# The output projection's groups between a head's scores and its products with the values

**Profile.** One profiled execution on the slowest core, in us unless ns is written; L12 is line 12 of the kernel. 1 busy time (PEld: TensorE's weight loads), 2 busy tenths in 40 slices (PEclk: granted clock), 3 DMA queues, 4 the chain that ended last, 5 costly groups with the idle time before them and its releaser, 6 DMA issues. The chain is left out here.

```text
span 1829.0 us, 21825 instructions
## 1 busy us (share of the span) xinstructions
PE 1729.6 (95%) x8477; PEld 1329.6 (73%) x8477; DVE 699.1 (38%) x1429; ACT 564.6 (31%) x924; POOL 343.2 (19%) x413
## 2 busy tenths in 40 slices
PE   3699999999979999997999999999999978999998
PEld 0699998677856666665668888888788865778776
DVE  1654542211114444443443434735552105544342
ACT  2321111111124434443440223425222124444432
POOL 1311111100002223222232124504201100110000
PEclk8799999999989999998999999999999989999999
DMA  9065454452245655554663311232323535332200
GB/s 336 24 228 182 137 168 175 151 184 75 83 156 178 204 162 191 171 177 164 204 214 124 104 46 35 95 130 76 103 82 124 177 104 166 124 108 76 70 24 35
DMA packets 122567, 245.40 MB, mean 134 GB/s; under 512 B 15445, under 2 KB 50417, under 8 KB 121442
## 3 DMA queue, kind: packets, MB, share of 16 engines
q1 hardware_dynamic: 101202, 176.13, 30.1%
q0 software_dynamic: 21264, 67.88, 9.6%
HBM read 170.95 MB, written 73.02 MB: 133 GB/s over the span
## 5 line engine op out<-in xcount | busy, mean ns | idle before, releaser
L1055 PE MATMUL trunk_ps<-w_hi,hT_hi 128*128 128x512 f32 x1008 | 411.7, 408 | 12.3 <-PEq L133 12.3
L1055 PE MATMUL trunk_ps<-w_hi,hT_lo 128*128 128x512 f32 x1008 | 402.0, 399 | 0.0
L1055 PE MATMUL trunk_ps<-w_lo,hT_hi 128*128 128x512 f32 x1008 | 398.3, 395 | 0.0
L1055 PEld LDWEIGHTS trunk_ps<-w_hi,hT_hi 128*128 128x128 f32 x1008 | 190.0, 189 | 72.3 <-issue 30.3
L1055 PEld LDWEIGHTS trunk_ps<-w_lo,hT_hi 128*128 128x128 f32 x1008 | 190.2, 189 | 49.5 <-issue 5.0
L1055 PEld LDWEIGHTS trunk_ps<-w_hi,hT_lo 128*128 128x128 f32 x1008 | 189.9, 188 | 44.6
L207 DVE TENSOR_TENSOR w_lo<-w_raw,w_hi 128x1024 fp32r<-128x1024 f32 x80 | 101.7, 1273 | 295.5 <-ACT w_hi L195 290.3
L539 PE MATMUL in_ps_o<-hT_hi,w_hi 128*128 128x384 f32 x384 | 131.5, 342 | 4.8 <-DVE hT_lo L631 4.8
L539 PE MATMUL in_ps_o<-hT_hi,w_lo 128*128 128x384 f32 x384 | 129.8, 338 | 0.0
L539 PE MATMUL in_ps_o<-hT_lo,w_hi 128*128 128x384 f32 x384 | 129.8, 338 | 0.0
L543 PE MATMUL in_ps_o<-w_hi,hT_hi 128*128 128x512 f32 x288 | 114.6, 398 | 0.0
(11 more groups left out here) (243 smaller groups left out, 2667.0 us busy)
## 6 DMA issues: line engine op xcount, KB each, us to landing
w_raw<-in_a_w_in SPq DMA_DIRECT2D x96, 256.0 KB, 3.0
room<-in_state_ret SPq DMA_DIRECT2D x64, 256.0 KB, 4.2
out_state_sample<-room POOLq DMA_DIRECT2D x64, 256.0 KB, 4.7
room<-in_b_ada_w SPq DMA_DIRECT2D x24, 512.0 KB, 6.3
scratch_qkT<-room POOLq DMA_DIRECT2D x48, 192.0 KB, 2.2
scratch_v<-room POOLq DMA_DIRECT2D x36, 256.0 KB, 2.7
room<-scratch_v SPq DMA_DIRECT2D x36, 256.0 KB, 4.3
scratch_o<-room POOLq DMA_DIRECT2D x36, 256.0 KB, 3.4
```

What stands on the lines that cost most here:

```text
L1055: ins = pe.matmul(ps[:, bank, :], h[:, k, t * P:(t + 1) * P], w[:, (C0 + j) % 2, k, :], start=k + m == 0, stop=k == KT - 1 and m == 2)
```

**Starting point.**

- median of 3 runs: 1831.05 us (1830.44 to 1831.13)
- profiled execution: its time, its span: 1830.82 us, 1829.0 us
- TensorE busy, of the span: 1729.6 us, 95%
- VectorE, ScalarE, GpSimd busy: 699.1, 564.6, 343.2 us
- TensorE busy in 1524 to 1560 us: 29.99 of 36.00 us
- TensorE busy in 1560 to 1811 us: 245.48 of 251.00 us

**Reference program.**

```python
def fox_attend(q, k, v, fq, fk, qpos, kpos):
    s = jnp.einsum('bqkgd,bskd->bkgqs', q, k) * (FOX_DH ** -0.5)
    s = s + fq_ - fk[:, :, :, None, :]
    s = jnp.where(kpos[None, :] <= qpos[:, None], s, -jnp.inf)
    p = jax.nn.softmax(s, axis=-1)
    o = jnp.einsum('bkgqs,bskd->bqkgd', p, v)      # 8 heads, 4 key heads, width 128
...
    o = o.reshape(b, L, FOX_W) * jax.nn.silu(g)
    return x + gate[:, None, :] * (o @ w_out)      # w_out: 1024 x 1024
```

**Modification.** In the loop over heads the groups of the output projection are moved ahead of `values(u)` and of the transposes that follow it. Their number per head becomes 0, 1, 2, 2, 3, 2, 3, 3, where it was 0, 2, 2, 2, 2, 2, 3, 3.

```diff
-    COUNT = [0, 2, 2, 2, 2, 2, 3, 3]
+    COUNT = [0, 1, 2, 2, 3, 2, 3, 3]
...
                 turn_weights(u)
                 if u + 2 < UNITS:
                     scores(u + 2)
-                values(u)
-                for key in extras(s, i):
-                    turn(key)
                 if s:
                     n0 = sum(COUNT[:i])
                     for c, h in ITEMS[n0:n0 + COUNT[i]]:
                         if h == 0 and 2 * (s - 1) + c:
                             pe.wait_ge(end_out, 2 * (s - 1) + c)
                         end(s - 1, c, h, END)
+                values(u)
+                for key in extras(s, i):
+                    turn(key)
             turn(("o", STEPS, 0))
```

**Forecast.** TensorE was taken to set the pace in steps 5 to 8, with only its waits changing; 4.1 + 4.1 + 1.8 - 3.9 = 6.1 us slower gave 1837.0 us, 8 times in 10 between 1831.5 and 1840.5 us.

**Effect.** The kernel needs nearly the same time, 0.31% more.

The changed kernel takes 1835.82 us (median of 9 runs, 1834.48 to 1839.89), the kernel before 1830.91 us (9 runs, 1826.24 to 1831.49). The ratio is 1.0031 (95% interval 1.0021 to 1.0041): 3.8 to 7.5 us slower, 4.9 us by the medians. In the profiled executions the span went from 1829.0 to 1834.2 us. TensorE's instructions are the same, 8477 matmuls, and its busy time is 1726.6 us where it was 1729.6: what grew is idle time.

The account below looks back on a forecast made before the run.

Parts of the forecast that it names:

- TensorE is dense in the late steps: Attention steps 5 to 8: TensorE sets the pace, 5.78 us per last-step head, leaving nothing to fill between scores and values.
- Behind queries and keys the wait: Next head's turning, second group, steps 5 to 8: waits for the transposes' buffer, 0.45 us nine times, 4.1 us.
- Behind the outputs' second half the wait: Next head's turning, steps 5 to 8: waits as the first half shows without projection between, 4.1 us over four steps.
- The early steps: Mostly early waits before values: 2.4 us gained, 1.5 more for hidden gaps and last two heads; steps 1 to 4 lose 1.8.
- The one long wait: Values waiting for ScalarE's copy of turned weights: longest wait, 1.8 us, stays because its filling group needs the later low part.
- The sum: Whole kernel: 4.1 + 4.1 + 1.8 - 3.9 = 6.1 us slower, 1837 us.

**Why the prediction was right.**

The kernel became slower, 1835.82 us against 1830.91 us (ratio 1.0031; the forecast was 1837.0 us), because the transposes of outputs, queries and keys now stand directly ahead of the next head's turning, whose second group needs the PSUM bank that they filled. Until now 1.4 us of projection groups stood between. In the steps with five to eight key blocks, where TensorE has no slack, this opened 13 new waits that cost 9.1 us, measured by the starts of TensorE's instructions. The new order gave back 4.5 us in the early steps and at the end.

- *TensorE is dense in the late steps, so nothing can be filled there.* Right. A head of the last step with no transposes behind it takes 5.78 us in either order.
- *Behind queries and keys the wait is 0.45 us, nine times, 4.1 us.* Right in mechanism and size: those heads are 0.46 us longer for the same groups. With the transposes ahead of the values in the changed kernel (1.1 to 1.6 us of other work for the 0.59 us copy in these steps) 0.44 to 0.48 us of each disappeared, with the groups still ahead of the values. So it is not the late products that cost.
- *Behind the outputs' second half the wait is as long as behind the first, 4.1 us over four steps.* Right in mechanism, too small: 1.24 us each, 5.0 us. The 4.1 us came from the waits view, which gives 1.0 us for each, because the modelled end of the transposes covers the first part. The Trainium skill ("Perfetto Trace Analysis", section "Tensor Engine Instruction (MATMUL, LD_WEIGHTS)") says that TensorE's end times are estimated and not observed. This trace agrees: the view shows 0.2 us for the waits behind queries and keys, the starts 0.46 us.
- *The early steps: 3.9 us gained, 1.8 us lost to new waits.* The step that failed in size. Measured were 3.4 us net in steps 1 to 4 and 1.1 us at the end of step 8, 4.5 us where 2.1 were forecast. The loss was about as forecast or a little more: the waits view shows some 2.5 us of new waits of the groups for the low part and for their accumulator. So it is the gain that was too small, some 7 us where 3.9 were counted. The gaps before the products with the values were wider than the waits view shows, for the same reason: heads 2 and 3 of steps 2, 3 and 4, for which the view before shows no such wait and which have the same groups in both kernels, became about 0.36, 0.26 and 0.15 us shorter each. The one long wait did stay: 1.8 us for the copy became 2.3 us for the low part.
- *The sum, 6.1 us slower.* The terms measured 5.0 + 4.1 - 4.5 = 4.6 us from the stage's first scores to its last matmul; the two misses, 0.9 us more lost and 2.4 us more gained, partly cancel, so the sum came nearer than its terms by some luck. That the halves are independent was shown: with the change in steps 5 to 8 alone the stage was 8.0 us longer than before; with it in steps 1 to 4 alone, the late steps were as before and steps 2 to 4 kept their gain. Step 1's share, 1.3 us, rests on the changed kernel's one trace, since the clock fell in step 1 of the other trace that has this order alone.

That the scores behind a waiting transpose wait too, and do not pass it, fits what the Trainium skill states ("PSUM — Partial Sum Buffer", section "Engine vs sequencer instructions"): matmuls start and complete in program order. In the changed kernel the fifth block's transpose started at 1652.44 us, when the copy had ended, and the scores only behind it.

**What to carry to other kernels.**

Work that stands behind a producer may be cover for its consumer: before moving it, list which waits it hides on both sides, and what will stand next to what. Where buffers rotate through two banks, the work between filling a bank and needing it again has to be as long as the reader needs. Here that was 1.28 us from the start of four transposes to the end of the wait for ScalarE's copy, and 0.88 us of other work left 0.4 us open. Moving the transposes ahead of the products with the values gave that distance back. With that and with VectorE making the low part first, the stage of the changed kernel became 8.3 us shorter than that of the kernel before. Measure short TensorE waits by the starts of instructions, since waits in the profile are short by the modelled ends (0.2 us shown where the starts give 0.46 us).

**What the hardware showed that was not expected.**

With the changed order in steps 1 to 4 alone, TensorE ran at half clock for some 10 of the 25.6 us of step 1 in the profiled execution. The windows of that run (stretch and length in us, busy us and instructions of PE, PEld, DVE, ACT and POOL, granted clock, DMA share, GB/s):

```profile
1528.00:1532.00 4.00, 2.04 (x18) 1.59 (x19) 2.51 (x9) 2.83 (x9) 0.00 (x0) 0.94 0.74 93
1532.00:1536.00 4.00, 2.05 (x10) 1.75 (x9) 2.07 (x8) 1.17 (x4) 0.00 (x0) 0.50 0.85 233
1536.00:1540.00 4.00, 4.00 (x14) 3.61 (x15) 1.51 (x6) 0.34 (x1) 0.00 (x0) 0.50 0.19 69
1540.00:1544.00 4.00, 4.00 (x20) 3.34 (x20) 2.27 (x10) 1.98 (x8) 0.00 (x0) 0.78 0.00 0
```

A granted clock of 0.50 is the 1.2 GHz level. Its timeline shows the fall and what it does to a 512-column matmul:

```profile
1531.69 0.77 PE L1893 MATMUL tail_ps<-room,tail_pT 128*128 128x128 f32 x2 [0.56 <-DVE tail_o L2067]
...
1533.32 0.63 PE L1860 MATMUL tail_ps<-tail_kT,tail_qT 128*128 128x128 f32 x2
1535.90 0.80 PE L1902 MATMUL tail_ps<-w_hi,tail_oT_hi 128*128 128x512 f32 x1 [1.95 <-DVE tail_oT_lo L2095]
1536.49 0.63 PE L1902 MATMUL tail_ps<-w_lo,tail_oT_hi 128*128 128x512 f32 x1
1536.92 0.63 PE L1902 MATMUL tail_ps<-w_hi,tail_oT_lo 128*128 128x512 f32 x1
```

The last two start 0.43 us apart; in the changed kernel's trace, at full clock, the same two start 0.23 us apart. The first slow instruction started at 1531.69 us, ahead of the first that the edit moved (1535.90 us), so in this execution the fall came before anything that the new order had moved. TensorE had been busy 2.04 of 4.00 us in the stretch in which it fell; in the changed kernel's trace, which kept full clock through step 1, it was 1.95 of 4.00 us. Step 1 took 3.08 us longer than in that trace, nearly the early steps' whole gain of 3.39 us. In the trace with the transposes ahead of the values the clock also stood at 0.50 from 1532 to 1540 us, and with the low part first as well at 0.62 from 1528 to 1532 us. In the traces of the kernel before and of the change in steps 5 to 8 alone it was 1.00 throughout step 1. So it fell in three of the four traces that have the new order in the early steps and in neither of the two that have the old one. Six executions do not show whether the order makes the fall likelier, and in how many of the unprofiled executions it falls stays open.
